# Expert gathers in a ring of twelve: dot products five slots ahead in place of seven, activation and weights in twos in place of fours

**Profiler page.** One profiled execution on the slowest core, in us unless ns is written; L12 is line 12 of the kernel. 1 busy time (PEld: TensorE's weight loads), 2 busy tenths in 40 slices (PEclk: granted clock), 3 DMA queues, 4 the chain that ended last, 5 costly groups with the idle time before them and its releaser, 6 DMA issues.

```text
span 1531.3 us, 12320 instructions
## 1 busy us (share of the span) xinstructions
PE 1324.2 (86%) x3470; PEld 600.1 (39%) x3470; DVE 1024.8 (67%) x2703; ACT 490.6 (32%) x1185; POOL 571.3 (37%) x516
## 2 busy tenths in 40 slices
PE   7998988998997897899897788899998878777877
PEld 3554433553442333444343343354343323222323
DVE  3238687785557866888537777888547777777454
ACT  2524334651222323562222234563222222222112
POOL 0004432344344432344344444444335445444441
PEclk9999998999899998999999999999999999999999
DMA  9809999999999999999999999999999999999996
GB/s 373 332 1 397 420 419 420 361 418 419 417 419 420 420 398 419 408 419 420 415 421 419 421 415 419 380 389 406 419 420 419 420 420 421 419 420 419 420 420 270
DMA packets 83891, 607.63 MB, mean 397 GB/s; under 512 B 9712, under 2 KB 10096, under 8 KB 11888
## 3 DMA queue, kind: packets, MB, share of 16 engines
q0 software_dynamic: 73728, 536.90, 85.4%
q1 hardware_dynamic: 9376, 69.66, 11.3%
q10 hardware_dynamic: 720, 0.29, 0.1%
HBM read 605.77 MB, written 1.05 MB: 396 GB/s over the span
## 4 chain that ended last, share of the span: by engine, by line
PE 48%; DMA 37%; DVE 9%; issue 3%; ACT 3%; POOL 1%; SPq 0%; DVEq 0%; ACTq 0%; POOLq 0%
DMA rows<-experts,ids 36%; PE even L987 18%; PE odd L987 12%; PE mm L858 11%; DVE rows L1316 4%; PE mm L917 1%; DMA rows<-w_in 1%; ACT diags L812 1%; PE odd L858 1%; PE tp L906 1%; PE odd L936 1%; PE tp L969 1%; PE tp L925 1%; POOL rows L663 1%; PE tp L917 0%
## 5 line engine op out<-in xcount | busy, mean ns | idle before, releaser
L663 POOL DMA_INDIRECT rows<-experts,ids x512 | 571.1, 1115 | 935.8 <-PE even L987 419.8
L1316 DVE SCALAR_TENSOR_TENSOR rows<-rows,h_ffn 128x1024 f32<-128x1024 f32 x512 | 626.8, 1226 | 370.5 <-DMA rows<-experts,ids 366.5
L987 PE MATMUL odd<-rows,diags 128*128 128x512 f32 x1024 | 497.5, 626 | 104.0 <-ACT diags L812 103.8
L987 PE MATMUL even<-rows,diags 128*128 128x512 f32 x1024 | 497.8, 617 | 53.7 <-ACT diags L812 53.6
L987 PEld LDWEIGHTS odd<-rows,diags 128*128 128x128 f32 x1024 | 193.3, 197 | 370.6 <-issue 199.2
L987 PEld LDWEIGHTS even<-rows,diags 128*128 128x128 f32 x1024 | 191.7, 195 | 295.2 <-issue 207.1
L812 ACT ACTIVATE diags<-cst,w_now 128x128 f32<-128x128 f32 x512 | 183.5, 391 | 224.4 <-DVE w_now L1310 224.4
L805 ACT ACTIVATE gelus<-dots 128x4 f32<-128x4 f32 (+2 forms) x133 | 27.3, 205 | 526.5 <-DVE rows L1316 526.3
L858 PE MATMUL mm<-weights,act_t 128*128 128x512 f32 x176 | 91.0, 603 | 0.3 <-DVE act_t L1176 0.3
L805 ACT ACT_TABLE_LOAD x56 | 71.8, 1283 | 1.0
L858 PE MATMUL mm<-rows,act_t 128*128 128x512 f32 (+2 forms) x144 | 60.0, 566 | 10.0 <-DMA rows<-w_in 10.0
(11 more groups left out here) (182 smaller groups left out, 932.7 us busy)
## 6 DMA issues: line engine op xcount, KB each, us to landing
weights<-w_in SPq DMA_DIRECT2D x16, 1024.0 KB, 9.4
weights<-w_query SPq DMA_DIRECT2D x12, 1024.0 KB, 9.4
rows<-w_in SPq DMA_DIRECT2D x5, 2048.0 KB, 22.8
rows<-experts,ids POOLq DMA_INDIRECT x512, 15.3
weights<-w_out SPq DMA_DIRECT2D x8, 1024.0 KB, 9.6
rows<-w_out SPq DMA_DIRECT2D x2, 2048.0 KB, 33.4
rows<-w_query SPq DMA_DIRECT2D x2, 2048.0 KB, 31.8
weights<-w_in SPq DMA_DIRECT2D x1, 2048.0 KB, 31.3
```

The source lines that it names most:

```text
L663: pool.indirect_dma_start(out=rows[:, n % RING, :], out_offset=None, in_=experts, in_offset=bass.IndirectOffsetOnAxis(ap=ids[:, n:n + 1], ...
L987: ins = nc.tensor.matmul(pairs[s % 2][c][:, :], diags[:, n % DIAGS, :], rows[:, n % RING, D + CW * c:D + CW * c + CW], start=(j == 0 and s ...
L1316: nc.vector.scalar_tensor_tensor(part, part, 1.0, h_ffn[:, m // SLOTS % 2, :], ALU.mult, ALU.mult, accum_out=dots[:, m % DOTS:m % DOTS + 1 ...
```

**Timings so far.**

- time, median of 3 runs: 1533.36 us (1532.04 to 1533.81)
- profiled execution, its own time: 1533.1 us
- its span: 1531.3 us
- TensorE busy: 1324.2 us (86%)
- VectorE busy: 1024.8 us (67%)
- ScalarE busy: 490.6 us (32%)
- GpSimd busy: 571.3 us (37%)
- moved by DMA: 607.63 MB, mean 397 GB/s; 536.90 MB of it by the gathers' queue
- chain that ended last: TensorE 48%, DMA 37%, VectorE 9%, issue 3%, ScalarE 3%

**Task.**

```python
def chunk(args):                       # 128 tokens
    xc, ic, gc = args                  # ic: (128, 8, 16) expert numbers, gc: their gates
    u = expert_down[ic]
    a = jax.nn.gelu(jnp.einsum('cd,chkd->chk', xc, u).astype(jnp.float32), approximate=False)
    w = (gc * a).astype(xc.dtype)
    return jnp.einsum('chk,chkd->cd', w, expert_up[ic])
```

**Patch.**

`LEAD` goes from 7 to 5 and `BATCH` from 4 to 2. `RING` stays 12, and `DIAGS` 6. In the opening, the dot products ahead of slot 0 are five in place of seven, and the first GELU and weights come after two of them.

```diff
 RING = 12
-LEAD = 7
-BATCH = 4
+LEAD = 5
+BATCH = 2
 DOTS = 16
 DIAGS = 6
...
-FOURS = TOTAL - 8
-LAST = FOURS - 4
-BATCHES = [(n, n + BATCH) for n in range(0, FOURS, BATCH)] + [(FOURS, FOURS + 2)] + [(n, n + 1) for n in range(FOURS + 2, TOTAL)]
+TWOS = TOTAL - 8
+LAST = TWOS - BATCH
+BATCHES = [(n, n + BATCH) for n in range(0, TWOS, BATCH)] + [(TWOS, TWOS + 2)] + [(n, n + 1) for n in range(TWOS + 2, TOTAL)]
...
     o += [("tk", 0, 1, part) for part in range(3)] + [("gm", 0, 0), ("dot", 0), ("dot", 1)]
-    o += [("tk", 0, 1, part) for part in range(3, 5)] + [("dot", 2), ("tk", 0, 1, 5), ("dot", 3), ("gelu", 0)]
-    o += [mm(("proj", 1, 6)), ("weigh", 0), ("dot", 4), ("dot", 5), ("diag", 0), ("dot", 6), ("ev", 1, 6)]
+    o += [("gelu", 0), ("tk", 0, 1, 3), ("tk", 0, 1, 4), ("weigh", 0), ("dot", 2), ("tk", 0, 1, 5), ("diag", 0), ("dot", 3), ("gelu", 1)]
+    o += [mm(("proj", 1, 6)), ("dot", 4), ("ev", 1, 6)]
     o += [("ge", 0, 1), ("gm", 0, 1)]
```

More of the change, by code:

```diff
@@ L290, in schedule @@
                 steps += at[k]
-    steps += [("diag", n) for n in range(LAST + 1, FOURS)] + [("up", n) for n in range(LAST, FOURS)]
-    for b in range(FOURS // BATCH, len(BATCHES)):
+    steps += [("diag", n) for n in range(LAST + 1, TWOS)] + [("up", n) for n in range(LAST, TWOS)]
+    for b in range(TWOS // BATCH, len(BATCHES)):
         first, end = BATCHES[b]
@@ L824, in _ @@
                     diag(n + 1)
-                    if (n + 3) % BATCH == 0 and n + 3 < FOURS:
+                    if (n + 3) % BATCH == 0 and n + 3 < TWOS:
                         gelu((n + 3) // BATCH)
@@ L1322, in _ @@
                     n = step[1]
-                    if (n + 2) % BATCH == 0 and n + 2 < FOURS:
+                    if (n + 2) % BATCH == 0 and n + 2 < TWOS:
                         weigh((n + 2) // BATCH)
```

**Outcome.** The edit hardly moved the run time (-0.26%).

| | before | changed |
|---|---|---|
| time, median of 20 runs each | 1533.61 us | 1530.20 us |
| ratio to the kernel before | | 0.9974, 95% interval 0.9969 to 0.9980 |
| span of the profiled execution | 1531.3 us | 1528.3 us |
| median time of a gather to its landing | 15.3 us | 20.2 us |
| ScalarE busy | 490.6 us | 572.0 us |

The change makes the kernel 3.4 us faster. 7.9 us were forecast.

The account below looks back on a forecast made before the run. The prediction took transfers to bound the kernel nearly everywhere after its opening. Its terms were 1533.4 - 10 (two attention stretches) + 2 (charge) = 1525.4 us; it predicted 1525.5 us, range 1518 to 1532.

Parts of the forecast that it names:

- The kernel is bound by its transfers, and the two gathers more in flight help.: Nearly everywhere after the opening: transfers bound; two more gathers, 5 us of transfer, can be ahead when an attention stretch begins.
- The charge of 2 us for activations, multiplications and table loads.: Where attention alternates with the activation: 2 us charged for added ScalarE and VectorE work, including up to 56 table loads.
- Each of the two stretches can give back at most 5 us: 5 + 5 = 10 us.: Slice 8 and slices 26 to 28, attention beside expert sums: two more gathers ahead give back at most 5 us each.
- shortfall of the mean rate: Transfer below 420 GB/s in the attention stretches, counted as time: 5.4 us in slice 8, 7.8 us in slices 26 to 28.
- The opening and the last sums after the last landing keep their lengths.: At the kernel's start and after its last gather lands: no change in time was forecast.
- The way to the other side: Attention stretches: table loads and VectorE-ScalarE meetings delay TensorE; 15 open loads cost 19 us, giving 1543 us; slower 0.09.

**Why the prediction was right in its direction and wrong in its size.**

The outcome is the difference of two large effects. Batches of two alone, with the dot products still seven slots ahead, made the kernel 11.0 us slower (1544.66 us); the dot products two slots later took 14.5 us off that (to 1530.20 us), of which 10.5 us are the two gathers more that can be in flight, for with these held back the changed kernel took 1540.70 us. What remains is 3.4 us (ratio 0.9974, 0.9969 to 0.9980). 7.9 us were forecast, as 10 us of gain less 2 us of charge, in the range of 1518 to 1532 us.

- **The kernel is bound by its transfers, and the two gathers more in flight help.** Right. The median gather takes 20.2 us to land for 15.3 us, as forecast.
- **The charge of 2 us for activations, multiplications and table loads.** This step failed by size. The batches alone cost 11.0 us, of which 1.7 us lie ahead of the first gather in the one profiled execution and are not explained. With the GELU replaced by a copy they cost 4.8 us, so about 6.2 us, uncertain by some 2 us, go with the GELU's table loads. The number of added loads was over-guessed (36 more in all, not up to 56: 19 of the GELU, 17 of the exponentials, whose tables have to be loaded back). But they crowd where attention alternates with the GELU, 26 for 16 in the second attention stretch: in a window of it ScalarE was busy for 9.21 of 10 us and TensorE for 8.72, where the same window of the kernel before has 6.28 and 10.00. The charge looked at the engine's total; the price is in the windows where ScalarE has no room.
- **"Each of the two stretches can give back at most 5 us: 5 + 5 = 10 us."** This step failed too: against the kernel before, those 10 us were not there to be won. It took the shortfall of the mean rate of sixteen DMA engines for time. A gather has landed when the slowest engine is done with it, and when the second attention stretch began in the kernel before, the slowest engine was 6.7 us behind the other fifteen, by the completion marks of the gathers: they ran out of work, it hardly did. In the changed kernel the 48 gathers of this stretch took 123.6 us for 124.1: 0.5 us, not 5. In the first stretch, where the slowest engine was only 0.7 us behind, 24 gathers took 61.8 us for 65.4: 3.6 us of the 5. The next 216 gathers gave 2.6 us of it back, and the last landing came 1.1 us earlier. With the GELU's table loads gone from both kernels, the change was still worth only about 1 us (1529.43 for 1530.39 us).
- **How well that is shown.** With one of the two matmuls of each expert sum left out in the second stretch of the kernel before, 4.0 us of the shortfall of the mean rate were filled, and from there to the last landing the gathers took 1.1 us less. The kernel's time went from 1533.47 to 1532.50 us, but its first gather came 1.9 us later in the profiled execution, so the times alone do not settle it. The landings are of one execution each. Up to that stretch this kernel is the same as the one before, and its first stretch took 62.8 us for 65.4: the 3.6 us above are not clear of such scatter. TensorE's granted clock from 250 to 270 us, as that stretch begins, was 0.74 in the kernel before and 0.91 in the changed one, and no run separates that from the change.
- **Where the 10 us did come true.** Against the kernel with batches of two alone the two stretches gave back 5.0 and 4.1 us (66.8 to 61.8 us, 127.7 to 123.6 us). There the crowded ScalarE had held TensorE up so much that the slowest engine, too, ran out of work. The two gathers ahead mend mostly what the smaller batches broke. Which of the two failed steps is the larger miss stays open, as a lead of five with batches of four was not measured.
- **"The opening and the last sums after the last landing keep their lengths."** Wrong for the end. From the last landing to the end it took 9.1 us and takes 7.2 us. Batches of two alone make it 11.4 us, and the shorter lead takes 4.2 us off that: sums that trail the dot products by five slots leave TensorE no queue when the last weights come. The forecast had nothing for these 1.9 us, which are more than half of the measured gain. So the right direction is in part luck: by the landings alone the profiled executions differ by 1 us.
- **The way to the other side,** table loads that hold TensorE up, was real: it is what the kernel with batches of two and the old lead shows. The shorter lead outweighs it.

How far this kernel can go by such changes: with the GELU's table loads out, the kernel before and the changed one stand at 1530.4 and 1529.4 us. The changed kernel is within 1 us of them. In the second of the two the slowest DMA engine is more than 1 us behind the others at nine of ten gathers, and 9.3 us at the last one. That more depth in the ring would only let fifteen engines run further ahead is argued from this, not tested.

**What to carry to other kernels.**

A dip of the mean transfer rate need not be time. Here it was time where the slowest DMA engine ran out of work (5.0 us in the first stretch, against the kernel with batches of two alone) and hardly any where that engine was 6.7 us behind (0.5 us). Look at the end of the transfers, where a DMA share near a sixteenth with gathers still landing at the old pace shows one engine that lags. Price a finer batch by the busy share of its engine in the fullest windows, with the table load of whatever comes after it, not by the engine's total. When a change makes two moves at once, each may be far larger than their sum, here 11.0 us one way and 14.5 us the other.

**What was not expected of the hardware.**

One of the sixteen DMA engines can be far behind the others: at the last gather the last completion mark came 4.5 us after the fifteenth in the kernel before, 5.8 us in the changed one and 9.3 us in the changed one with the GELU replaced by a copy. There a single engine still had 10 us of work when the others were idle (DMA share 0.06), and it was not slower at a packet: its packets of 8 KB took 309 to 321 ns, eight to a gather, and of those of all engines between 400 and 500 us in the same kernel 98 of 100 took 309 to 324 ns. So it had more to do; what that was, and whether the last mark is always the same engine's, is not shown. Between gathers 336 and 511 the gathers landed in 451.2 to 453.4 us in all the kernels, whatever the lead or the batch.
